# All squares of two RMS norms ahead of a group of projections, and the smaller norm one tile earlier

**Trace summary.** How to read it: one execution, slowest core, us unless ns; L and a number is a source line. 1 busy time by engine, 2 the same in 40 slices (tenths; PEclk the granted TensorE clock), 3 DMA queues, 4 the chain that set the end, 5 groups by cost and what they waited for, 6 DMA issues and landing times. The chain is left out here.

```text
span 1437.0 us, 24414 instructions
## 1 busy us (share of the span) xinstructions
PE 1346.4 (94%) x9026; PEld 1165.8 (81%) x9026; DVE 1011.9 (70%) x1768; ACT 638.9 (44%) x1279; POOL 200.7 (14%) x280
## 2 busy tenths in 40 slices
PE   6799999889989999898999989999999999899987
PEld 4587677768868778677898789999899978899967
DVE  0698876798695995997535767665665786665974
ACT  2426753421321412324324745554465556365563
POOL 2001222000000000022100730000211005210034
PEclk7799999999999999998999999999999999899989
DMA  7963124167485684863431046555655441355511
GB/s 280 281 210 113 48 90 158 67 218 256 151 286 206 234 296 160 280 242 92 129 89 60 2 125 199 188 178 165 200 197 194 154 157 61 121 184 179 187 57 45
DMA packets 67511, 234.83 MB, mean 163 GB/s; under 512 B 7264, under 2 KB 12384, under 8 KB 67296
## 3 DMA queue, kind: packets, MB, share of 16 engines
q1 hardware_dynamic: 67424, 233.67, 49.7%
HBM read 232.59 MB, written 1.05 MB: 163 GB/s over the span
## 5 line engine op out<-in xcount | busy, mean ns | idle before, releaser
L814 DVE TENSOR_TENSOR wlo<-raw,whi 128x1024 fp32r<-128x1024 f32 x284 | 350.1, 1234 | 165.6 <-ACT whi L536 157.0
L536 ACT ACTIVATE whi<-raw 128x1024 fp32r<-128x1024 f32 x284 | 299.7, 1055 | 275.2 <-PE ps L1409 261.9
L1407 PE MATMUL ps<-Hh,whi 128*128 128x512 f32 (+1 forms) x848 | 296.1, 349 | 14.5 <-DVE Hl L940 14.5
L1408 PE MATMUL ps<-Hl,whi 128*128 128x512 f32 (+1 forms) x848 | 294.4, 347 | 0.0
L1409 PE MATMUL ps<-Hh,wlo 128*128 128x512 f32 (+1 forms) x848 | 294.0, 347 | 0.0
L1407 PEld LDWEIGHTS ps<-Hh,whi 128*128 128x128 f32 x848 | 162.3, 191 | 38.3 <-issue 14.5
L1407 PE MATMUL ps<-HIDh,whi 128*128 128x512 f32 (+1 forms) x512 | 177.1, 346 | 17.0 <-DVE HIDl L1130 17.0
L1407 PE MATMUL ps<-Gh,whi 128*128 128x256 f32 x624 | 178.2, 286 | 3.8 <-DVE Gl L940 3.8
L1409 PEld LDWEIGHTS ps<-Hh,wlo 128*128 128x128 f32 x848 | 162.2, 191 | 21.6
L1408 PEld LDWEIGHTS ps<-Hl,whi 128*128 128x128 f32 x848 | 162.3, 191 | 21.3
L1408 PE MATMUL ps<-Gl,whi 128*128 128x256 f32 x624 | 177.0, 284 | 0.0
(11 more groups left out here) (222 smaller groups left out, 2048.2 us busy)
## 6 DMA issues: line engine op xcount, KB each, us to landing
raw<-wall SPq DMA_DIRECT2D x284, 512.0 KB, 4.3
aring<-aall SPq DMA_DIRECT2D x144, 512.0 KB, 4.6
AL<-ali SPq DMA_DIRECT2D x14, 192.0 KB, 5.6
X<-xin SPq DMA_DIRECT2D x1, 2048.0 KB, 11.4
BI<-rpb SPq DMA_DIRECT2D x4, 512.0 KB, 15.9
out<-X SPq DMA_DIRECT2D x4, 256.0 KB, 2.3
cst<-const SPq DMA_DIRECT2D x1, 960.0 KB, 11.3
par<-prm SPq DMA_DIRECT2D x1, 134.5 KB, 2.3
```

Of the source, the lines that this page charges most:

```text
L536: act.activation(whi[:, slot, :], raw[:, slot, :], ACT.Copy).then_inc(sem("w_hi"), 1)
L814: dve.tensor_tensor(wlo[:, slot, :], raw[:, slot, :], whi[:, slot, :].bitcast(F32), ALU.subtract)\
L1407: pe.matmul(o, a[0], b[0], start=first, stop=False)
L1408: pe.matmul(o, a[0], b[1], start=False, stop=False)
```

**Timings so far.**

| what | value |
|---|---|
| median of three runs | 1439.73 us (1438.86 to 1440.39) |
| profiled execution, its own time | 1438.86 us |
| its span in the trace | 1437.0 us |
| TensorE matmul busy | 1346.4 us, 94% |
| VectorE, ScalarE, GpSimd busy | 1011.9, 638.9, 200.7 us |
| mean granted TensorE clock | 0.959; 1.00 in the stretches of the change |
| one projected tile, from the evacuations that start at 1065.83 and 1068.65 | 2.82 us |
| layer 0: first split of the group starts, evacuation of its fourth tile | 1071.88, 1079.91 us |
| layer 1: the same two | 1269.32, 1277.48 us |

**Computes.**

```python
h = x * (1.0 + scale) + shift
(p_cq, p_ckv, p_kr, p_qb, p_kb, p_vb, p_qc, p_kc, p_vc,
 p_qi, p_ki, p_wi, p_gate) = jnp.split(h @ w_in[l], SPLIT_POINTS, axis=-1)
cq = rms_norm(p_cq, q_norm_g[l])      # 768 wide: 6 tiles of 128, norm "q"
ckv = rms_norm(p_ckv, kv_norm_g[l])   # 256 wide: 2 tiles of 128, norm "kv"
qa = heads(cq @ w_uq[l], A_HEADS)
ka_nope = heads(ckv @ w_uk[l], A_HEADS)
va = heads(ckv @ w_uv[l], A_HEADS)
```

**Modification.** In each of the two layers ScalarE does all eight squares (six of norm q, two of norm kv) before the first tile of the second group, where it did two in each of the first four steps. On VectorE and TensorE, the variance and the sums of norm kv come after tile 7 of the group, where they came after tile 8, and its modulation and spread after tile 9, where they came after tile 10; ScalarE's `his` of norm kv moves likewise.

```diff
@@ scalar @@
                 act.activation(KX[64:128, :], KK[0:64, :], ACT.Copy).then_inc(sem("ki_shift"), 1)
+                squares(norms[f"q{l}"])
+                squares(norms[f"kv{l}"])
                 for i in range(6):
                     ahead(u0 + 9 + i)
-
-                    for k in (2 * i, 2 * i + 1):
-                        if k < 6:
-                            square(norms[f"q{l}"], k)
-                        elif k < 8:
-                            square(norms[f"kv{l}"], k - 6)
                     evac(p_b[l], i)
                 his(norms[f"q{l}"])
-                for i in range(6, 10):
+                for i in range(6, 9):
                     ahead(u0 + 9 + i)
                     evac(p_b[l], i)
                 his(norms[f"kv{l}"])
-                for i in range(10, B2_FM2):
+                for i in range(9, B2_FM2):
                     ahead(u0 + 9 + i)
                     evac(p_b[l], i)
@@ vector @@
                 modulate(norms[f"q{l}"])
-                steps(p_b[l], 6, 8)
+                steps(p_b[l], 6, 7)
                 variance(norms[f"kv{l}"])
-                steps(p_b[l], 8, 10)
+                steps(p_b[l], 7, 9)
                 modulate(norms[f"kv{l}"])
-                steps(p_b[l], 10, B2_FM2)
+                steps(p_b[l], 9, B2_FM2)
@@ tensor @@
                 spread(norms[f"q{l}"])
-                project(p_b[l], 6, 8, Gx)
+                project(p_b[l], 6, 7, Gx)
                 sums(norms[f"kv{l}"])
-                project(p_b[l], 8, 10, Gx)
+                project(p_b[l], 7, 9, Gx)
                 spread(norms[f"kv{l}"])
-                project(p_b[l], 10, B2_FM2, Gx)
+                project(p_b[l], 9, B2_FM2, Gx)
```

**Forecast.** TensorE was taken to set the pace, at 2.82 us a tile. Weight stops of 2.5 + 2.1 us, less 0.5 given back, plus 0.2 for norm kv, made 4.3 us lost: 1443.9 us, range 1441.8 to 1446.2.

**Outcome.** Change in run time: +0.55%.

| | before | after |
|---|---|---|
| median of six runs | 1439.37 us | 1446.53 us |
| ratio, 95% interval | | 1.0055 (1.0039 to 1.0073) |
| profiled execution, its own time | 1438.86 us | 1446.62 us |
| its span | 1437.0 us | 1444.8 us |

The kernel became slower by 0.55%, 7.9 us by the ratio and 5.6 to 10.5 us by its interval. It does the same work: 9026 matmuls, as before, and TensorE was busy for 1348.6 us against 1346.4.

A forecast was written before the change was run, and what follows sets the result against it.

The forecast's parts named there:

- the early squares: ScalarE, ahead of the fourth tile's weight split: eight squares make the low half late, at about 1079.4 to 1080.0 instead of 1074.20.
- loss of 4.3 us: Both layers together: 2.5 + 2.1 us of weight stops, less 0.5 given back, plus 0.2 for the earlier norm kv.
- 0.5 us given back: Layer 0, before the sums: TensorE's 0.54 us wait for GpSimd's last addition goes.
- the earlier norm of two tiles frees nothing that TensorE waits for ... 0 to 0.4 us lost in all: Norm kv one tile sooner: no gain, its spread comes close to the reciprocal root, 0 to 0.4 us lost.
- TensorE stops for 2.3 to 2.9 us: Fourth tile, layer 0: TensorE waits that long for the late low half of the weights; about 2.1 us in layer 1.
- the forecast's most favourable case: Additions at 1.07 us with VectorE idle, stops about 1.4 us each, the rest absorbed: 1441.8 us; within 0.2%, chance 0.18.
- nothing is absorbed later: After the two stages: later work takes up none of the 4.3 us, as TensorE goes on to lead.
- TensorE's pace as fixed: Projections in both layers: TensorE does one tile in 2.82 us without a break and sets the pace.
- but for 0.2: The sum's 0.2 us for moving norm kv one tile sooner, given as 0 to 0.4 us lost.

**Why the prediction was wrong.**

The direction was right (slower), the size was not: 1443.9 us was forecast, with 1441.8 to 1446.2 as range, and 1446.53 us came. The main cause of the loss is one that the forecast did not have, and the cause that it had, the early squares, cost nothing that the times resolve; so even the direction came out for another reason than the one given. (The forecast's loss of 4.3 us on 1439.73 us gives 1444.0 us, not 1443.9; this changes nothing.)

**The main cause.** With norm kv (two tiles wide) moved one tile forward, TensorE reaches the sums of its squares while VectorE still reads the spread root of norm q (six tiles wide) out of PSUM bank 7, where those sums are to be written. `sums` waits by its semaphore for the last multiplication of norm q by that root, and TensorE stands idle for 1.71 us in each layer. Behind that the granted clock falls to 0.50 (1.2 GHz): in layer 0 the products behind the sums start 0.21 instead of 0.12 us apart for 2.7 us. With the wait filled by twelve products that nobody reads, the clock stayed at 1.00 and the two stages took 1.5 and 1.4 us less; that is the price of the clock, by one trace of each kernel. Norm kv moved alone made the kernel slower by 0.41% (0.30 to 0.52%), with the wait and the fall of the clock in both layers. The changed kernel with those sums in bank 6, where they need not wait, and nothing else altered, took 1439.09 us against 1439.69 us before, with no wait and the clock at 1.00. So the wait for the bank, with the fall of the clock behind it, is shown as the main cause. In the traces the two stages, from the copy of the index keys to the first products that read it, lost 8.2 us together: twice 1.7 us of wait, 2.9 us of clock, 1.6 us of stops for late weights less the 0.5 us given back, and 0.8 us that these terms leave open.

**Step that failed: "the earlier norm of two tiles frees nothing that TensorE waits for ... 0 to 0.4 us lost in all".** The forecast compared the time of norm kv's root with the place of its spread, which is two tiles behind the sums and which TensorE did not wait for in the changed kernel either, and left out the wait at the head of `sums`. The numbers were in the trace before. In layer 0 VectorE's last multiplication of norm q began at 1091.48 and took 0.48 us, so it was done at 1091.96, and the sums of norm kv started at 1093.00. The slack was 1.04 us, the move took one tile, 2.82 us, away, and 2.82 - 1.04 gives 1.8 us of wait; 1.71 us was measured in each layer.

**Term that was mis-sized: "TensorE stops for 2.3 to 2.9 us" in layer 0 and about 2.1 in layer 1 for the late weights.** The forecast put all eight squares ahead of the split of the fourth tile's weights and had that split late. The mechanism was right: the eighth square hangs on GpSimd's third addition, and the weight split on the squares. The stop was 0.79 and 0.8 us. The three additions were taken at 3.8 to 4.4 us together, from 1.07 us for one called alone and 1.36 to 1.69 us for one in a row. All of these ran beside VectorE's splits of weights, the one of 1.07 us too, of which 0.48 us lay beside a split. The change itself takes those splits away from beside them, and three additions took 2.37 us from the start of the first to the end of the third, pauses included. The split began 3.61 us after the first square and not over 5. So even the forecast's most favourable case, stops of 1.4 us at 1.07 us an addition, had them too long. The Trainium skill, "GPSIMD Engine Reference", section "Specifications", says that GpSimd's SBUF interface is shared with VectorE and that VectorE instructions with two SBUF inputs contend for it. By that rule the trace agrees: the split is such an instruction, an addition took 0.73 us beside an idle VectorE, and each addition that began during a split of layer 0 took 1.07 us or more and ended 0.57 to 0.60 us after it. With the squares ahead alone the kernel took 1439.93 us against 1439.69, ratio 1.0002 (0.9992 to 1.0012), so this half of the change cost nothing that the times resolve.

**Step that was right: 0.5 us given back.** TensorE's wait of 0.54 us before the sums of norm q in layer 0 is gone.

**Step that was right: nothing is absorbed later.** The two stages lost 8.2 us and the span 7.8 us. How long the rest of the program takes differs from trace to trace, though: with norm kv alone moved, the stretch behind the second stage took 117.3 us against 119.9 before, at a mean granted clock of 0.95 against 0.93.

**The clock was not in the sum.** The forecast took TensorE's pace as fixed. The Trainium skill, "TensorE: Matmul & The Clock Gate", Part 1, says that the engine's clock has two levels, 1.2 and 2.4 GHz, and that being busy is what keeps the higher one. By that rule the trace agrees: the fall to 0.50 followed an idle stretch of 1.71 us with eight products of two columns behind it, and with the same wait filled by twelve products it did not come.

Two errors of opposite sign brought the forecast nearer to the result than its reasons were: the stops for weights were forecast at 4.6 us and took 1.6, and the wait and the clock, 6.3 us together, were left out but for 0.2. That the two partly cancelled was luck.

**What to carry to other kernels.**

When an instruction is moved forward on an in-order engine, list every semaphore that it waits on, the one that frees its PSUM bank among them, and compare each one's time with the new place, not only the result that the moved part waits for. Count an idle stretch of TensorE at more than its length if the granted clock could fall behind it: here 1.71 us cost 3.2 us. And where a change takes work from beside another engine, look for one of that engine's instructions that nothing held up, and check on the timeline of the other engine that it was so: an addition of 0.74 us stood in the trace before, beside the many that took 1.07 us or more.

**What the runs showed of the hardware.**

- Idle stretches of TensorE of 0.54 us (before, layer 0) and 0.79 us (weights) left the granted clock at 1.00. The idle stretch of 1.71 us with the narrow products behind it was followed by 0.50 in each of the four cases traced: two layers with the whole change, two with norm kv alone. The same narrow products without the idle stretch left it at 1.00.
- An addition of two 128x256 float32 tiles on GpSimd took 0.73 us with VectorE idle. Begun during one of VectorE's splits it took 1.07 us, and on average 1.69 us in a row, and ended 0.57 to 0.60 us after the split (layer 0, four cases). Begun 0.02 us ahead of a split it took 0.74 us, and the split took 1.80 us instead of 1.23.
